# Plain fp32 attention in the convolution's buffers, earlier places for weight blocks, a ring of 16, the first xs tap on ScalarE

## The edit

Attention's operands (latent values, latent queries, rotary parts, probabilities) are kept as plain fp32 in one copy; the scores and the latent values are plain fp32 products. The latent values are formed chunk by chunk (five times, column halves of 64, in bank 5) and no longer in two halves. The probabilities and the latent output live in the buffers of the convolution, so the eight places where x was open for weight blocks as soon as the last xs tile has been multiplied. The ring has 16 places and not 12; four keys places are left of six, and two token places are gone. The blocks z4 to z7 come after xs7. The first tap of each xs convolution (a multiply and an add of the bias) is done on ScalarE and not on VectorE. The sums behind the state weights take three products in place of ten. The functions `kpe_hi/lo`, `kv_hi/lo`, `q_lat_hi/lo`, `kv_tok_hi/lo` and `probs_lo` with their waits are gone. The core of the diff:

```diff
-    + [b for m in range(3, 6) for b in ((f"z{2 * m - 6}", D, False), (f"xs{m}", D, True), (f"z{2 * m - 5}", D, False))]
-    + [("xs6", D, True), ("xs7", D, True), ("z6", D, False), ("z7", D, False), ("uv0", 4 * KKV * DV, False)]
+    + [b for m in range(3, 5) for b in ((f"z{2 * m - 6}", D, False), (f"xs{m}", D, True), (f"z{2 * m - 5}", D, False))]
+    + [(f"xs{m}", D, True) for m in range(5, XT)]
+    + [(f"z{k}", D, False) for k in range(4, KD)] + [("uv0", 4 * KKV * DV, False)]
     + [(f"out{k}", D, False) for k in range(KD, KD + 4)]
     + [("uv1", 4 * KKV * DV, False)]
...
-RING = 12
-
-
-RING_AT, PART_AT, WEIGHED_AT, STATE_AT, KEYS_AT, TOKENS_AT, X_AT = (
-    0, RING, RING + PARTS, RING + PARTS + 2, RING + PARTS + 6, RING + PARTS + 12, RING + PARTS + 14)
+RING = 16
+
+
+RING_AT, PART_AT, WEIGHED_AT, STATE_AT, KEYS_AT, X_AT = (
+    0, RING, RING + PARTS, RING + PARTS + 2, RING + PARTS + 6, RING + PARTS + 10)
 HOMES = X_AT + 8
 LATE = AT["uv0"] + RING
 ORDER = (
     [PART_AT + (len(SPLITS) - PARTS + x) % PARTS for x in range(PARTS)]
+    + [X_AT + x for x in range(8)]
     + [WEIGHED_AT, WEIGHED_AT + 1]
     + [STATE_AT + x for x in range(4)]
-    + [KEYS_AT + x for x in range(6)]
-    + [LATE % RING]
-    + [TOKENS_AT + x for x in range(2)]
-    + [X_AT + x for x in range(8)]
-    + [(LATE + x) % RING for x in range(1, RING)]
+    + [KEYS_AT + x for x in range(4)]
+    + [(LATE + x) % RING for x in range(RING)]
 )
 QUEUED = 3
...
+                load(name)
             sp.wait_ge(s_st, XT // 2)
-            for name in late[3:5]:
+            for name in late[11:13]:
                 load(name)
-
             sp.wait_ge(s_y, 1)
-            for name in late[5:9]:
+            for name in late[13:17]:
                 load(name)
-
             sp.wait_ge(s_S, RT)
-            for name in late[9:16]:
+            for name in late[17:20]:
                 load(name)
-
-            sp.wait_ge(s_ol, 2)
-            for name in late[16:18]:
+            sp.wait_ge(s_ol, RT)
+            for name in late[20:-12]:
                 load(name)
-
-            sp.wait_ge(*used("uv1"))
-            for name in late[18:26]:
-                load(name)
-            sp.wait_ge(s_kvt, KKV)
+            sp.wait_ge(*used(f"out{KD - 1}"))
             for h in range(2):
                 sp.dma_start(gain_l[h * OWN:(h + 1) * OWN, :],
                              gains[1:2, h * BANK:(h + 1) * BANK].broadcast_to([OWN, BANK])).then_inc(s_gain, 16)
-            for name in late[26:]:
+            for name in late[-12:]:
                 load(name)
...
+            def first_tap(name):
+                i = CONVS.index(name)
+                c = CONV_CH[name]
+                act.wait_ge(s_evac, TILE[name] + 1)
+                act.wait_ge(s_silu, i - 1)
+                if i >= 4:
+                    act.wait_ge(s_xturn, i - 3)
+                sc.activation(conv[i % 2][:, :], xpad[i % 2][:, TAPS - 1:TAPS - 1 + TOK], ACT.Identity,
+                              scale=vech[:, (TAPS - 1) * CT + c:(TAPS - 1) * CT + c + 1],
+                              bias=vech[:, TAPS * CT + c:TAPS * CT + c + 1]).then_inc(s_tapped, 1)
...
                     for ct in range(KKV):
-                        mm(out, qlat_hi[:, ct, q], kv_hi[:, ct, c0:c1], start=ct == 0, stop=False)
-                        mm(out, qlat_hi[:, ct, q], kv_lo[:, ct, c0:c1], start=False, stop=False)
-                        mm(out, qlat_lo[:, ct, q], kv_hi[:, ct, c0:c1], start=False, stop=False)
-                    mm(out, qpe_hi[:, q], kpe_hi[:, c0:c1], start=False, stop=False)
-                    mm(out, qpe_hi[:, q], kpe_lo[:, c0:c1], start=False, stop=False)
-                    mm(out, qpe_lo[:, q], kpe_hi[:, c0:c1], start=False, stop=False)
+                        mm(out, qlat[:, ct, q], kv_t[:, ct, c0:c1], start=ct == 0, stop=False)
+                    mm(out, qpe[:, q], kpe[:, c0:c1], start=False, stop=False)
                     ins = mm(out, pick_bf[:, q], mask_bf[:, c0:c1], start=False, stop=True)
...
-                    pe.wait_ge(s_plo, 2 * r)
+                    pe.wait_ge(s_pt, r)
+                    pe.wait_ge(s_olc, r)
                 else:
                     pe.wait_ge(s_xdte, XT)
+                    pe.wait_ge(s_xw_tok, XT)
                     pe.wait_ge(s_stc, XT // 2)
-                if r == 3:
...
 
-            def latent_values(h):
+            def latent_values(r):
+                w = rows(r)
+                pe.wait_ge(s_pt, r + 1)
                 for ct in range(KKV):
                     for t in range(KEYT):
                         k = key_rows(t)
-                        out = ps[:, (6, 0)[h] + ct, 0:HALF]
-                        c, q = slice(ct * P, (ct + 1) * P), slice(h * HALF, (h + 1) * HALF)
-                        lower = probs_lo[:, t, q] if t < PAST else probs_lo_end[:, q]
-                        mm(out, kv_tok_hi[0:k, t, c], probs_t[0:k, t, q], start=t == 0, stop=False)
-                        mm(out, kv_tok_hi[0:k, t, c], lower, start=False, stop=False)
-                        ins = mm(out, kv_tok_lo[0:k, t, c], probs_t[0:k, t, q], start=False, stop=t == KEYT - 1)
+                        for h in range(2):
+                            c = ct * P + h * HP
+                            ins = mm(ps[h * HP:(h + 1) * HP, 5, ct * w:(ct + 1) * w], kv_tok[0:k, t, c:c + HP],
+                                     probs_t[r % 2][0:k, t, 0:w], start=ct == 0 and t == 0, stop=t == KEYT - 1,
+                                     skip_group_check=True)
                 ins.then_inc(s_ol, 1)
 
             def head_values(i):
-                pe.wait_ge(s_olc, i + 1)
...
+            def y_block(k):
+                pe.wait_ge(*landed(f"out{k}"))
+                out_block(k, range(KD), gz[:, k - KD, :]).then_inc(s_used, 1)
+
             pe.wait_ge(s_mask, 1)
             pe.wait_ge(s_evac, TILE["xs6"] + 1)
             scores(0)
-            z_block(KD - 2)
-            z_block(KD - 1)
+            z_block(4)
+            z_block(5)
             pe.wait_ge(s_evac, TILE["xs7"] + 1)
             scores(1)
             turn_values(XT - 1)
+            z_block(6)
+            z_block(7)
             past_state(XT // 2 - 1)
+            turn_probs(0)
             pe.wait_ge(s_exp, 1)
             scores(2)
-            turn_probs(0)
-            pe.wait_ge(s_zs, 1)
-            pe.wait_ge(s_stc, XT // 2)
-            pe.wait_ge(s_xw_tok, XT)
-            pe.wait_ge(s_cs, GROUPS)
-            pe.wait_ge(s_M, 1)
-            for m in range(XT):
-                for b in range(2):
-                    h = 2 * m + b
-                    out = ps[b * HP:(b + 1) * HP, 6 + m // 4, m % 4 * WIN:(m % 4 + 1) * WIN]
-                    mm(out, state[:, h * SP:(h + 1) * SP], cs[:, h, :], start=m % 4 == 0, stop=False, skip_group_check=True)
-                    ins = mm(out, xs_tok[:, h * SP:(h + 1) * SP], dec[:, h, :], start=False, stop=True,
-                             skip_group_check=True)
-            ins.then_inc(s_y, 1)
+            latent_values(0)
+            own_values()
             turn_probs(1)
             pe.wait_ge(s_exp, 2)
             scores(3)
+            latent_values(1)
             turn_probs(2)
             pe.wait_ge(s_exp, 3)
             scores(4)
-            pe.wait_ge(s_plo, 6)
+            latent_values(2)
+            pe.wait_ge(s_yv, 1)
             pe.wait_ge(s_ysum, 1)
-            mm(ps[:, 5, 0:GROUPS * WIN], ones[:, :], ysum[:, :, :], start=True, stop=True, skip_group_check=True)\
+            mm(ps[:, 6, 0:GROUPS * WIN], ones[:, :], ysum[:, :, :], start=True, stop=True, skip_group_check=True)\
                 .then_inc(s_yss, 1)
-            pe.wait_ge(s_yv, 1)
-            latent_values(0)
             turn_probs(3)
             pe.wait_ge(s_exp, RT)
             head_values(0)
+            latent_values(3)
+            pe.wait_ge(s_yn, 1)
+            y_block(8)
             turn_probs(4)
-            pe.wait_ge(s_yn, 1)
-            for k in range(KD, 2 * KD):
-                if k == KD + 2:
-                    pe.wait_ge(s_plo, 2 * RT)
-                    latent_values(1)
-                if k == KD + 4:
-                    head_values(1)
-                pe.wait_ge(*landed(f"out{k}"))
-                out_block(k, range(KD), gz[:, k - KD, :]).then_inc(s_used, 1)
+            y_block(9)
+            latent_values(4)
+            y_block(10)
+            y_block(11)
+            head_values(1)
+            for k in range(12, 2 * KD):
+                y_block(k)
             pe.wait_ge(s_attsum, 1)
-            mm(ps[:, 5, 2 * WIN:3 * WIN], ones[:, :], sum_a[:, :], start=True, stop=True, skip_group_check=True)\
+            mm(ps[:, 5, 0:WIN], ones[:, :], sum_a[:, :], start=True, stop=True, skip_group_check=True)\
                 .then_inc(s_attss, 1)
```

More of the change, by code:

```diff
@@ L247, in layer @@
[L247 to L253, removed]
+        kv_t = at("kv_t", [P, KKV, TOK], A_L, 0)
@@ L255, in layer @@
```

(188 more changed lines are left out.)

95 lines of the change are left out of this document (34 added, 61 removed).

## The program it belongs to

```python
hn = rms_norm(h, norm_mix_pre)
q_c, kv_c, k_pe, z, xbc, dt_raw = split_cols(hn @ w_in, IN_SPLITS)
# attention, for each head, over all earlier tokens:
s = q_nope . k_nope + q_pe . k_pe          # scores
p = softmax(mask(s * SOFTMAX_SCALE))
o = p @ v
# Mamba-2: xs, B, C = silu(causal_dwconv(xbc, width 4)); states; y; gate by silu(z); norm
mix = concat([rms_norm(attn), ssm]) @ w_out
h = h + rms_norm(mix)
hn = rms_norm(h)
u = causal_dwconv(hn @ w_up, width 3); g, v = split(u)
h = h + rms_norm((silu(g) * v) @ w_down)
```

## Baseline

| what | before |
|---|---|
| time, median of 3 | 301.36 us (301.11 to 302.9) |
| profiled execution: its own time | 301.89 us |
| its span, slowest core | 300.2 us (cores 292.6 to 300.2) |
| PE busy | 263.5 us, 88% |
| DVE busy | 159.4 us, 53% |
| ACT busy | 85.9 us, 29% |
| HBM read | 64.14 MB, 215 GB/s over the span |

### Profiler output for the unedited kernel

The page is one execution under the profiler, slowest core; times in us unless marked ns, Lnnn a source line. Parts: engine busy times, 40 slices in busy tenths (PEclk is TensorE's granted clock), DMA queues, the critical chain, the costliest instruction groups (busy, mean ns, idle before and its releaser), DMA issues.

```text
span 300.2 us, 8878 instructions; the slowest of 8 cores (292.6 to 300.2 us)
## 1 busy us (share of the span) xinstructions
PE 263.5 (88%) x3953; PEld 244.1 (81%) x3953; DVE 159.4 (53%) x322; ACT 85.9 (29%) x181; POOL 11.7 (4%) x33
## 2 busy tenths in 40 slices
PE   8899999999897999989897989885998899968792
PEld 8799988899796999988797879784897888846661
DVE  2497798955488678673846120307354433331233
ACT  2652514704234022001323320102442222221041
POOL 8032000000000000000000000000000000000000
PEclk9999999979999799999999559998999998886676
DMA  6998965937814065521698970889998799898971
GB/s 144 285 258 255 278 207 147 287 97 222 274 67 136 5 212 168 174 82 24 215 280 266 304 247 27 299 248 290 294 300 294 256 301 292 275 295 301 280 236 35
DMA packets 18704, 64.97 MB, mean 216 GB/s; under 512 B 2208, under 2 KB 2344, under 8 KB 18666
## 3 DMA queue, kind: packets, MB, share of 16 engines
q1 hardware_dynamic: 18586, 64.28, 69.1%
q10 hardware_dynamic: 80, 0.13, 0.2%
HBM read 64.14 MB, written 0.26 MB: 215 GB/s over the span
## 4 chain that ended last, share of the span: by engine, by line
PE 40%; DMA 38%; DVE 13%; ACT 3%; issue 3%; SPq 1%; DVEq 0%
DMA block<-w_up_d 26%; DMA block<-w_dn_d 9%; PE ps L1204 6%; PE ps L1205 6%; PE ps L1206 6%; PE ps L1212 6%; DMA x<-x_t_d 3%; PE ps L1377 3%; DVE conv L867 3%; PE ps L1193 3%; PE ps L1465 2%; PE ps L1310 2%; PE ps L1467 1%; PE ps L1466 1%; DVE xpad L852 1%
## 5 line engine op out<-in xcount | busy, mean ns | idle before, releaser
L1212 PEld LDWEIGHTS ps<-x,block 128*64 128x64 f32 x1408 | 52.3, 154 | 14.1 <-issue 7.6
L1204 PE MATMUL ps<-x_hi,weights_hi 128*128 128x264 f32 (+1 forms) x208 | 62.1, 299 | 1.3 <-DVE x_lo L802 1.2
L1212 PE MATMUL ps<-x,block 128*64 128x66 f32 x1408 | 53.7, 240 | 9.7 <-issue 4.0
L1206 PE MATMUL ps<-x_hi,weights_lo 128*128 128x264 f32 (+1 forms) x208 | 59.4, 286 | 0.0
L1205 PE MATMUL ps<-x_lo,weights_hi 128*128 128x264 f32 (+1 forms) x208 | 59.4, 286 | 0.0
L1204 PEld LDWEIGHTS ps<-x_hi,weights_hi 128*128 128x128 f32 (+1 forms) x208 | 39.1, 188 | 2.8 <-issue 1.8
L1205 PEld LDWEIGHTS ps<-x_lo,weights_hi 128*128 128x128 f32 (+1 forms) x208 | 39.1, 188 | 0.2
L1206 PEld LDWEIGHTS ps<-x_hi,weights_lo 128*128 128x128 f32 (+1 forms) x208 | 38.9, 187 | 0.0
L1579 PE MATMUL ps<-block,act 128*64 128x256 f32 x176 | 26.8, 420 | 3.3 <-DMA block<-w_dn_d 3.3
L867 DVE SCALAR_TENSOR_TENSOR conv<-xpad,halved_taps,conv 128x528 f32<-128x528 f32 x30 | 23.0, 768 | 0.9
L1579 PEld LDWEIGHTS ps<-block,act 128*64 128x64 f32 x176 | 14.6, 150 | 7.4 <-DVE act L1164 2.0
(11 more groups left out here) (253 smaller groups left out, 398.8 us busy)
## 6 DMA issues: line engine op xcount, KB each, us to landing
block<-w_up_d SPq DMA_DIRECT2D x44, 512.0 KB, 5.6
block<-w_dn_d SPq DMA_DIRECT2D x22, 512.0 KB, 5.4
block<-w_out_d SPq DMA_DIRECT2D x16, 512.0 KB, 4.7
block<-w_xs_d SPq DMA_DIRECT2D x8, 512.0 KB, 5.5
block<-w_z_d SPq DMA_DIRECT2D x8, 512.0 KB, 5.2
block<-w_uq_d SPq DMA_DIRECT2D x4, 512.0 KB, 5.1
x<-x_t_d SPq DMA_DIRECT2D x3, 528.0 KB, 11.3
block<-w_q_d SPq DMA_DIRECT2D x4, 384.0 KB, 5.5
```

Of the source, the lines that this page charges most:

```text
L1204: mm(out, hi[:, w], xhi[:, k, c0:c1], start=k == 0, stop=False)
L1206: ins = mm(out, lo[:, w], xhi[:, k, c0:c1], start=False, stop=k == KD - 1)
L1212: ins = mm(ps[h * HP:(h + 1) * HP, bank, col0:col0 + n], w[:, h * HP:(h + 1) * HP], moving, start=first, stop=last, skip_group_check=True)
```

## Forecast, written ahead of the run

TensorE was taken to bound the kernel from the xs tiles through attention, arriving weight blocks from 185 us on. From 301 us, 10 for the gate network starting earlier and 9 for its shrinking gave 282 us, between 274 and 293.

## On the chip

Faster: a run takes 5.8% less time than it did.

| what | before | after |
|---|---|---|
| median | 301.24 us (299.97 to 302.9, 4 runs) | 283.49 us (282.87 to 284.05, 4 runs) |
| ratio of after to before, 95% interval | | 0.942 (0.936 to 0.948) |
| profiled span, slowest core | 300.2 us | 281.1 us |
| PE, DVE, ACT busy | 263.5, 159.4, 85.9 us | 253.6, 148.2, 90.5 us |
| HBM read | 64.14 MB, 215 GB/s | 64.14 MB, 229 GB/s |

The changed kernel is 17.8 us faster.

A forecast was written before the change was run, and what follows sets the result against it.

The forecast's parts named there:

- The first tap: The xs convolutions: ScalarE takes eight first taps from VectorE; no size given.
- Early places: Gate network loads: 36 blocks from uv0 on, not 28, issued before attention ends; its 100 us shrink by 8 to 10% at most.
- TensorE's shorter products: Attention as plain fp32: scores about 4.0 to 3.0 us, five times, save 5 us; latent values save 3 us.
- The clock: Attention's end: the low clock of 176 to 184 us, 0.75, is exposed too; no size given.
- VectorE's relief: VectorE loses the low halves of the split and ten waits for them; no size given.
- The strongest way to a slower time: Attention's five-fold chain through one bank: TensorE waits about 2.5 us each, 12 us against 9 saved; 304 us, slower 0.03.

## Looking back

### Why the prediction was right in its time and wrong in one of its terms

The main cause is shown. Most of the 17.8 us come from two things of similar size. The gate network's weight blocks no longer wait for attention to end: with the places withheld again, and nothing else changed, the kernel took 289.5 us and not 283.5. And VectorE and ScalarE no longer make the high and low halves of attention's operands while the xs tiles run: with that work and its waits put back, their results unused, it took 289.8 us. Both, and the first tap on VectorE, together gave 298.3 us, against 301.0 for the kernel before on the same chip.

- **Time.** 282 us was forecast, between 274 and 293; 283.5 us was measured. The forecast's sum was 301 - 10 - 9, by its wording 10 us for the gate network starting earlier and 9 us for its getting shorter. By TensorE's first up block it starts 12.3 us earlier (194.51 against 206.77 us), and from there to the end of the span it takes 86.6 us and not 93.4, 6.8 us less.
- **Early places: the mechanism was right, the size somewhat too large.** The forecast had eight more blocks issued before attention ends, and the gate network shortened by 8 to 10 of 100 us until TensorE's own work bounds it. The block behind the hole in the load queue was queued 21.2 us earlier (164.15 against 185.38 us); with the places withheld it came at 174.76 us, so places carry one half of that and TensorE's being earlier the other. The places' half, 10.6 us, is worth 6.0 us at the end. The likely reason, read from the trace and not tested alone, is that TensorE is busy 19.5 of 20 us from 230 to 250 us, and blocks that come earlier still find it occupied.
- **TensorE's shorter products: the step that failed.** The forecast had plain fp32 take 5 us off the scores and 3 us off the latent values, and with this the gate network start earlier. It priced a one-pass product of 264 columns at 0.22 us, from one row of the trace of the kernel before. That row lies at 166.5 us, just as the clock fell to 1.2 GHz, the lower of its levels (0.50 granted from 168 to 176 us). At 2.4 GHz the same kind of product starts every 0.12 us. Both stand in the timeline of the kernel before, first at the low level and then at the high one:

```profile
166.98 0.42 PE L1466 MATMUL ps<-probs_lo,kv_tok_hi 128*128 128x264 f32 x1
167.20 0.42 PE L1467 MATMUL ps<-probs_t,kv_tok_lo 128*128 128x264 f32 x1
...
181.42 0.28 PE L1466 MATMUL ps<-probs_lo,kv_tok_hi 128*128 128x264 f32 x1
181.54 0.28 PE L1467 MATMUL ps<-probs_t,kv_tok_lo 128*128 128x264 f32 x1
```

A chunk of scores took 2.6 us before (20 products, 140.84 to 143.41 us) and takes 3.0 us after (127.95 to 130.94 us). A half of the latent values took 4.45 us at the full clock (180.83 to 185.28 us), 8.9 us for both; the five chunks now take four times 2.42 and once 2.33 us, 12.0 us. By these readings plain fp32 costs TensorE 5 x 0.4 + 3.1 = 5 us here and saves none; no run put the split products back.

The chain of waits of the changed kernel shows the new products at the full clock, four records (two plain fp32 products of 264 columns) in 0.89 us, 0.445 us each against 3 x 0.12 = 0.36 us for the three one-pass products that each of them replaced:

```profile
128.11 0.89 PE ps L1406 x4
...
129.56 0.89 PE ps L1406 x4
```

On back-to-back products the Trainium skill, "TensorE: Matmul & The Clock Gate", "Wait — 56ns, not 53.3ns?", gives N / 1.2 GHz from start to start at the low level and N / 2.4 GHz + 2.5 ns at the high one. An estimate by that rule for 264 columns is 0.220 and 0.113 us; the trace has 0.22 and, slightly above, 0.12. For true fp32 the Trainium skill, "FP8 and Floating Point Precision", "TensorE Precision Notes", counts four passes. An estimate from it is 4 x 264 / 2.4 GHz = 0.44 us; the trace agrees with 0.89 / 2 = 0.445 us.

- **The clock: right, and it hid the miss.** The forecast named the low clock of 176 to 184 us as exposed but gave it no term. Before, 168 to 184 us ran at 0.50 and 0.75: 8 x 0.5 + 8 x 0.25 = 6 us of full-clock work lost. In the changed kernel the same part of the program has 1.00. That gain and a wait of 2.0 us for the y_square_sum, which is gone, nearly cancel the 5 us of longer products and the 2.0 us of the z4 and z5 blocks that now stand here: attention took 51.1 us before (140.84 to 191.97) and 52.0 us after. Why the clock stays up was not isolated. It stayed at 1.00 in attention in every run, also in the one at 298.3 us, on all eight cores, so it belongs to what all of them kept, the plain fp32 products and the new order of attention, and not to the places, the halves' work or the tap. Before, it fell after waits of 1.5 and 2.0 us among short products; after, the waits there are 0.8 us or less.
- **VectorE's relief: named, not priced, and a third of the gain.** "VectorE loses its low halves and ten waits" stood in the forecast in these terms, without a number. Put back, that work costs 6.3 us, some 2 us of which may be the stand-in's own (it makes TensorE wait 2.3 us at a place where the kernel before waited 0.3). It is spent ahead of attention: TensorE waited 5.6 us for VectorE and ScalarE between 54 and 141 us, now 0.5 us, and its clock stood at 0.96 from 54 to 98 us and 0.94 from 98 to 128 us, now at 1.00.
- **The first tap** was listed with it and is worth nothing that can be measured: on VectorE again, 282.9 us (ratio to before 0.939, against 0.942 with it on ScalarE).
- **The strongest way to a slower time**, the five-fold chain of turn, copy, product and copy leaving TensorE waiting 2.5 us each time, did not come: the waits there were 0.6, 0.5 and 0.8 us. It took the right thing to be at risk, since some 12 us of added products in attention made the kernel 10.1 us slower.

So the sum came out partly by luck: 8 to 9 us that were to come from shorter products came instead, against 5 us that these products cost, from the clock in attention and from VectorE's relief, neither of which had a number. About 2.7 us of the gain stay unassigned even with all three edits taken back (and 6 us by the sum of the single runs, with some 2 us of noise on each). The three products in place of ten for the state weights (ten took 57.3 to 59.5 us, three 57.2 to 57.8 us, 1.6 us) and the waits of 2.2 and 1.7 us for x_weighted and xs_tok, with the low clock behind them, are candidates that were not run alone.

### What to carry to other kernels

Before a row's duration is used as a price, read the granted clock of its stretch: 0.22 and 0.12 us were the same instruction. Judge a split into high and low halves also by the engines that make the halves: here TensorE's three one-pass products of 264 columns (0.36 us) were cheaper than one plain fp32 product (0.445 us), and the gain of giving the split up came from VectorE and ScalarE. And where the chain of waits names transfers, ask how near the second engine is: giving back 10.6 us of head start cost 6.0 us, and some 12 us more of TensorE's work cost 10.1 us although the chain named transfers for 52%.

### What the runs showed of the hardware that was not expected

- Pairs of plain fp32 products in two column halves of 64 with 106 columns take 2.42 us for 20 products (144.65 to 147.07 us), 0.24 us a pair, where scaling the pair of 66 columns of the z blocks (2.02 / 16 = 0.13 us) gives 0.20 us. A weight load of one of these took 0.136 us in the records (median; 0.128 to 0.139), the same for 16 rows as for 128:

```profile
L1435 PEld LDWEIGHTS ps<-probs_t,kv_tok x40: 128/136/139, 144.6 to 146.8; 128*64 128x64 f32 x32, 16*64 16x64 f32 x8
L1435 PE MATMUL ps<-probs_t,kv_tok x40: 249/254/305, 144.7 to 146.9; 128*64 128x106 f32 x32, 16*64 16x106 f32 x8
```

- The first tap takes ScalarE 0.83 us for 128 x 528, VectorE 0.56 us, and moving it back to VectorE changed the time by 0.6 us, within the noise.
